# Bias, mask and modulation work rearranged at the start of a two-layer decoder trunk

**Trace summary.** How to read it: one execution, slowest core, us unless ns; L and a number is a source line. 1 busy time by engine, 2 the same in 40 slices (tenths; PEclk the granted TensorE clock), 3 DMA queues, 4 the chain that set the end, 5 groups by cost and what they waited for, 6 DMA issues and landing times.

```text
span 1413.8 us, 18510 instructions
## 1 busy us (share of the span) xinstructions
PE 1349.3 (95%) x7297; PEld 1129.9 (80%) x7297; DVE 1007.9 (71%) x1475; ACT 699.8 (50%) x997; POOL 1.2 (0%) x9
## 2 busy tenths in 40 slices
PE   2799999999999999999989999999999999999997
PEld 1688887999877887888868888789987778788886
DVE  5788877487887757787756887756889767567553
ACT  2543335555667447334365333464456654644343
POOL 0000000000000000000000000000000000000000
PEclk9799999999999999999999999999999999999999
DMA  9999885654343544998828998738334455297550
GB/s 336 321 348 326 301 287 188 179 155 150 134 160 134 199 149 156 336 312 302 292 90 286 306 305 298 263 96 239 127 136 170 135 169 189 81 322 252 179 178 30
DMA packets 211078, 304.48 MB, mean 215 GB/s; under 512 B 12039, under 2 KB 145935, under 8 KB 210992
## 3 DMA queue, kind: packets, MB, share of 16 engines
q1 hardware_dynamic: 208024, 300.68, 63.3%
q10 hardware_dynamic: 2968, 2.62, 0.6%
HBM read 302.19 MB, written 1.07 MB: 215 GB/s over the span
## 4 chain that ended last, share of the span: by engine, by line
PE 83%; DVE 7%; ACT 4%; issue 3%; DMA 2%; SPq 1%; ACTq 0%; DVEq 0%
PE ps L1382 24%; PE ps L1384 24%; PE ps L1383 24%; ACT w_hi L606 2%; PE ps L1578 2%; DMA arena<-in_ada_w 1%; PE ps L1479 1%; DVE w_lo L897 1%; PE ps L1395 1%; PE ps L1550 1%; PE ps L1791 1%; PE ps L1599 1%; DVE arena L940 1%; DVE x L985 1%; DVE arena L970 1%
## 5 line engine op out<-in xcount | busy, mean ns | idle before, releaser
L897 DVE TENSOR_TENSOR w_lo<-w_raw,w_hi 128x2048 fp32r<-128x2048 f32 x204 | 466.2, 2288 | 145.2 <-ACT w_hi L606 144.5
L606 ACT ACTIVATE w_hi<-w_raw 128x2048 fp32r<-128x2048 f32 x204 | 389.8, 1911 | 184.2 <-PE ps L1384 144.7
L1382 PE MATMUL ps<-w_hi,h_hi 128*128 128x512 f32 (+2 forms) x1056 | 410.9, 389 | 12.2 <-DVE h_lo L948 12.2
L1384 PE MATMUL ps<-w_hi,h_lo 128*128 128x512 f32 (+2 forms) x1056 | 401.0, 380 | 0.0
L1383 PE MATMUL ps<-w_lo,h_hi 128*128 128x512 f32 (+2 forms) x1056 | 400.9, 380 | 0.0
L1382 PEld LDWEIGHTS ps<-w_hi,h_hi 128*128 128x128 f32 x1056 | 200.8, 190 | 52.7 <-issue 14.9
L1384 PEld LDWEIGHTS ps<-w_hi,h_lo 128*128 128x128 f32 x1056 | 200.8, 190 | 38.1
L1383 PEld LDWEIGHTS ps<-w_lo,h_hi 128*128 128x128 f32 x1056 | 201.2, 191 | 36.9 <-issue 1.9
L1382 PE MATMUL ps<-w_hi,act_hi 128*128 128x512 f32 x480 | 189.7, 395 | 7.9 <-DVE act_lo L1031 7.9
L1384 PE MATMUL ps<-w_hi,act_lo 128*128 128x512 f32 x480 | 188.1, 392 | 0.0
L1383 PE MATMUL ps<-w_lo,act_hi 128*128 128x512 f32 x480 | 188.0, 392 | 0.0
(11 more groups left out here) (205 smaller groups left out, 1277.1 us busy)
## 6 DMA issues: line engine op xcount, KB each, us to landing
arena<-in_ada_w SPq DMA_DIRECT2D x52, 1024.0 KB, 7.6
w_raw<-in_w_in SPq DMA_DIRECT2D x104, 512.0 KB, 4.4
w_raw<-in_ffn_w_gate SPq DMA_DIRECT2D x88, 512.0 KB, 3.9
w_raw<-in_ffn_w_up SPq DMA_DIRECT2D x88, 512.0 KB, 4.9
w_raw<-in_ffn_w_down SPq DMA_DIRECT2D x88, 512.0 KB, 4.4
arena<-in_ada_w SPq DMA_DIRECT2D x40, 512.0 KB, 6.4
w_raw<-in_w_branch SPq DMA_DIRECT2D x24, 512.0 KB, 4.8
w_raw<-in_w_out SPq DMA_DIRECT2D x16, 512.0 KB, 4.0
```

The source lines that it names most:

```text
L606: act.activation(w_hi[:, u % RING, :], w_raw[:, u % RAW, :], ACT.Copy).then_inc(hi_ready, 1)
L897: dve.tensor_tensor(w_lo[:, u % RING, :], w_raw[:, u % RAW, :], w_hi[:, u % RING, :].bitcast(F32), ALU.subtract).then_inc(lo_ready, 1)
L1382: pe.matmul(out_, lh, rh, start=first, stop=False, skip_group_check=True)
L1384: return pe.matmul(out_, ll, rh, start=False, stop=last, skip_group_check=True)
```

**Old kernel.**

| what | value |
|---|---|
| time, median of three | 1416.21 us |
| the profiled execution: time / span | 1415.57 us / 1413.8 us |
| TensorE busy | 1349.3 us, 95% of the span |
| VectorE busy / ScalarE busy | 1007.9 us, 71% / 699.8 us, 50% |
| share of TensorE in the chain that ended last | 83% |
| the transfers of ScalarE's own queue (bias tables, masks, scratch): bytes | 2.62 MB of 304.48 MB |
| granted TensorE clock, mean | 0.984 of full speed |

**Computes.**

```python
def swiglu(h, w_gate, w_up, w_down):
    return (jax.nn.silu(h @ w_gate) * (h @ w_up)) @ w_down

def sandwich(x, mod, i, ln_pre, ln_post, fn, res_w):
    shift, scale, gate = mod[:, i, 0][:, None, :], mod[:, i, 1][:, None, :], mod[:, i, 2][:, None, :]
    h = rms_norm(x, ln_pre[i]) * (1 + scale) + shift
    return x + res_w * gate * rms_norm(fn(h), ln_post[i])

def reference(x, c, ...):
    c_act = jax.nn.silu(c)
    for l in range(DEPTH):                       # DEPTH = 2
        mod = (c_act @ ada_w[l] + ada_b[l]).reshape(bsz, N_SUB, 3, D_MODEL)
        x = sandwich(x, mod, 0, ...ffn 0..., FFN_RES)
        x = sandwich(x, mod, 1, ...token_mixing..., 1.0)
        x = sandwich(x, mod, 2, ...ffn 1..., FFN_RES)
```

**Change tried.** Three things are rearranged. The bias tables (two transfers) and the masks and sinks (six transfers) are issued by ScalarE's queue at the end of steps 4, 5 and 6 of the first FFN, in place of the setup. Of the 16 modulation pieces, TensorE takes numbers 3, 6, 10 and 13: it multiplies them with `c_act` spread over 64 columns (`c_wide`, written by ScalarE) and accumulates in the two PSUM banks in which `first_columns` then adds VectorE's sums; VectorE sums the other twelve. TensorE also runs six 512-column float32 products whose result nobody reads, four ahead of the second `first_columns` and two behind it. And ScalarE rounds the third weight unit between the two token tiles, not behind them.

```diff
@@ constants, regions, semaphores @@
+ON_PE = (3, 6, 10, 13)
...
+        c_wide = region(13056, KC, WIDE)
...
+        ada_on_pe = sem("ada_on_pe")
+        c_spread = sem("c_spread")
...
@@ -351,6 +355,10 @@
 
             return ((l * NSUB + s) * TOK + t) * 2 + half + 1
 
+        def taken(n, on_pe):
+
+            return sum((i in ON_PE) == on_pe for i in range(n + 1))
+
         def sums_bank(n):
 
             return MID if n % 2 == 0 else QB + 1
@@ -462,10 +470,14 @@
             sp.dma_start(buckets[0:33].rearrange("r a b -> r (a b)"), A["k_buckets"]).then_inc(setup_in[1], 16)
             sp.dma_start(rel[0:32], A["rel_bias"]).then_inc(setup_in[1], 16)
 
+            def piece_free(n):
+
+                sp.wait_ge(ada_on_pe if n in ON_PE else ada_done, taken(n, n in ON_PE))
+
             def first_modulation(n):
 
                 if n >= 4:
-                    sp.wait_ge(ada_done, n - 3)
+                    piece_free(n - 4)
                 b, k = n // KC, n % KC
                 sp.dma_start(ada_raw[:, n % 4, :],
                              A["ada_w"][0, k * P:k * P + P, b * D:b * D + D]).then_inc(ada_full[n % 4], 16)
@@ -493,7 +505,7 @@
                 if k >= 4:
                     sp.wait_ge(gate_sums, k - 3)
                 else:
-                    sp.wait_ge(ada_done, 13 + k)
+                    piece_free(12 + k)
                 sp.dma_start(ada_raw[:, k % 4, :], A["ada_w"][0, k * P:k * P + P, 2 * D:3 * D]).then_inc(ada_gate[k % 4], 16)
 
             for n in range(4, 8):
@@ -671,6 +683,22 @@
                 if s == 0:
                     hi_parts(l, k + 3)
 
+            def bias_load(i):
+
+                if i == 0:
+                    act.wait_ge(scratch_out, 16)
+                act.dma_start(bias[:, HEADS * i:HEADS * i + HEADS, :],
+                              bass.AP(tensor=A["scratch"].tensor, offset=i * 8 * 384, ap=[[1, P], [384, 8], [1, 256]])).then_inc(setup_in[2], 16)
+
+            def mask_loads():
+
+                for dst, src in ((neg_tri, "k_negtri"), (causal01, "k_causal01"), (causal_neg, "k_causalneg")):
+                    act.dma_start(dst[:, :], A[src]).then_inc(const_in, 16)
+                act.dma_start(cmp_neg[:, :, :], A["k_cmpneg"]).then_inc(const_in, 16)
+                act.dma_start(cmp_01[:, :, :], A["k_cmp01"]).then_inc(const_in, 16)
+                act.dma_start(sink[:, :, :].rearrange("p l h -> p (l h)"),
+                              A["attn_sinks"].rearrange("l h -> (l h)").unsqueeze(0).to_broadcast([P, DEPTH * HEADS])).then_inc(const_in, 16)
+
             def ffn(l, f):
                 k0 = f * (FFN_UNITS + MIX_UNITS)
                 opened = l > 0 or f > 0
@@ -695,6 +723,10 @@
 
                 for j in range(FSTEPS - 1):
                     step(j, max(3 * j, 1), lambda i: hi_parts(l, k0 + 3 * j + AHEAD + i))
+                    if not opened and j in (4, 5):
+                        bias_load(j - 4)
+                    if not opened and j == 6:
+                        mask_loads()
 
                 def next_units(i):
                     if i == 0:
@@ -781,6 +813,8 @@
             act.wait_ge(setup_dve, 1)
             act.activation(c_act[:, :], stat[:, 8:16], ACT.Silu).then_inc(setup_in[3], 1)
 
+            act.wait_ge(setup_in[3], 6)
+            act.activation(c_wide[:, :, :], c_act[:, :].unsqueeze(2).to_broadcast([P, KC, WIDE]), ACT.Copy).then_inc(c_spread, 1)
             act.wait_ge(setup_dve, 3)
             act.dma_start(A["scratch"][:, :, :].rearrange("a h n -> h a n"), vec[0:8, :, 0:384]).then_inc(scratch_out, 16)
             act.wait_ge(x_in, 16)
@@ -791,21 +825,10 @@
                 scale_x(0, 0, t)
             hi_parts(0, 0)
             hi_parts(0, 1)
-            act.wait_ge(scratch_out, 16)
-            sc = A["scratch"]
-            for i in range(2):
-                act.dma_start(bias[:, HEADS * i:HEADS * i + HEADS, :],
-                              bass.AP(tensor=sc.tensor, offset=i * 8 * 384, ap=[[1, P], [384, 8], [1, 256]])).then_inc(setup_in[2], 16)
-            for dst, src in ((neg_tri, "k_negtri"), (causal01, "k_causal01"), (causal_neg, "k_causalneg")):
-                act.dma_start(dst[:, :], A[src]).then_inc(const_in, 16)
-            act.dma_start(cmp_neg[:, :, :], A["k_cmpneg"]).then_inc(const_in, 16)
-            act.dma_start(cmp_01[:, :, :], A["k_cmp01"]).then_inc(const_in, 16)
-            act.dma_start(sink[:, :, :].rearrange("p l h -> p (l h)"),
-                          A["attn_sinks"].rearrange("l h -> (l h)").unsqueeze(0).to_broadcast([P, DEPTH * HEADS])).then_inc(const_in, 16)
             act.wait_ge(mod_made, mods_before(0, 0))
             high_h(0, 0, 0)
+            hi_parts(0, 2)
             high_h(0, 0, 1)
-            hi_parts(0, 2)
             hi_parts(0, 3)
             act.preload_act_table_set(SILU)
             for l in range(DEPTH):
@@ -1176,13 +1199,15 @@
             dve.wait_ge(setup_in[3], 6)
 
             def first_sum(n):
+                if n in ON_PE:
+                    return
                 b, k = n // KC, n % KC
                 acc = ada_acc[:, b * D:b * D + D]
                 dve.wait_ge(ada_full[n % 4], 16 * (n // 4 + 1))
                 if k == 0:
                     ins = dve.tensor_scalar(out=acc, in0=ada_raw[:, n % 4, :], scalar1=c_act[:, k:k + 1], scalar2=None, op0=ALU.mult)
                 else:
-                    dve.wait_ge(ada_done, n)
+                    dve.wait_ge(ada_done, taken(n, False) - 1)
                     ins = dve.scalar_tensor_tensor(out=acc, in0=ada_raw[:, n % 4, :], scalar=c_act[:, k:k + 1],
                                                    in1=acc, op0=ALU.mult, op1=ALU.add)
                 ins.then_inc(ada_done, 1)
@@ -1207,9 +1232,11 @@
             for n in range(14, 16):
                 first_sum(n)
             dve.wait_ge(setup_pe, 10)
-            shift(0, 0, 0)
-            gain(0, 0, KC)
-            dve.wait_ge(mod_made, mods_before(0, 0))
+            cols = [ps[:, GU + b, :].rearrange("p (c w) -> p c w", w=WIDE)[:, :, 0] for b in range(2)]
+            mods.counted(dve.tensor_tensor(modc[:, 0, 0:KC], cols[0], adab_t[:, 0:KC], ALU.add))
+            mods.done(dve.tensor_tensor(modc[:, 0, KC:2 * KC], cols[1], adab_t[:, KC:2 * KC], ALU.add))
+            mods.done(dve.scalar_tensor_tensor(out=mod_a[:, 0, :], in0=modc[:, 0, KC:2 * KC], scalar=1.0,
+                                               in1=ln_t[:, 0, 0:KC], op0=ALU.add, op1=ALU.mult))
             for t in range(TOK):
                 for q in range(2):
                     shift_quarter(0, 0, t, q)
@@ -1637,15 +1664,32 @@
                                 start=True, stop=True)
             ins.then_inc(setup_pe, 1)
 
+            def first_piece(n):
+
+                b, k = n // KC, n % KC
+                pe.wait_ge(ada_full[n % 4], 16 * (n // 4 + 1))
+                for c in range(KC):
+                    ins = pe.matmul(ps[:, GU + b, c * WIDE:c * WIDE + WIDE], ada_raw[:, n % 4, c * P:c * P + P], c_wide[:, k, :],
+                                    start=n == ON_PE[2 * b] and c == 0, stop=False, skip_group_check=True)
+                ins.then_inc(ada_on_pe, 1)
+
             def first_columns(b):
 
-                pe.wait_ge(ada_done, KC * b + KC)
+                pe.wait_ge(ada_done, taken(KC * b + KC - 1, False))
                 for c in range(KC):
                     i = b * KC + c
-                    ins = pe.matmul(ps[:, MODB, 256 + i:256 + i + WIDE], ada_acc[:, i * P:i * P + P], ones[:, :], start=True, stop=True,
-                                    skip_group_check=True)
+                    ins = pe.matmul(ps[:, GU + b, c * WIDE:c * WIDE + WIDE], ada_acc[:, i * P:i * P + P], ones[:, :],
+                                    start=False, stop=True, skip_group_check=True)
                 ins.then_inc(setup_pe, 1)
 
+            def idle_products(n):
+
+                for i in range(n):
+                    pe.matmul(ps[:, MODB, :], ident[:, :], x[:, 0, 0:512], start=True, stop=True, skip_group_check=True)
+
+            pe.wait_ge(setup_dve, 3)
+            pe.wait_ge(c_spread, 1)
+            first_piece(ON_PE[0])
             pe.wait_ge(setup_in[0], 64)
             for i in range(2):
                 pe.transpose(ps[:, 6, 64 * i:64 * i + 48], arena[0:48, 12416 + P * i:12416 + P * i + P], ident[0:48, 0:48]).then_inc(setup_pe, 1)
@@ -1654,10 +1698,16 @@
             for i in range(2):
                 pe.transpose(ps[0:DH, 6, 384 + DH * i:384 + DH * i + DH], arena[0:DH, 12928 + DH * i:12928 + DH * i + DH],
                              ident[0:DH, 0:DH]).then_inc(setup_pe, 1)
+            first_piece(ON_PE[1])
+            first_columns(0)
+            first_piece(ON_PE[2])
             for t in range(TOK):
                 h_columns(0, 0, t)
-            first_columns(0)
+            first_piece(ON_PE[3])
+            pe.wait_ge(x_in, 16)
+            idle_products(4)
             first_columns(1)
+            idle_products(2)
```

**Effect.** Faster: a run takes 0.63% less time than it did.

The changed kernel takes 1407.37 us (median of five, 1404.84 to 1409.49) against 1416.21 us before: a ratio of 0.9937, 95% interval 0.9924 to 0.9950, so 8.8 us or 0.6% faster. The profiled execution took 1408.01 us, with a span of 1406.2 us; the page now has TensorE busy for 1364.8 us (97%), of which the idle products and the four pieces are part, and a mean granted clock of 0.991.

A forecast was written before the change was run, and what follows sets the result against it. The path to the first FFN product (last modulation piece, VectorE's sum, TensorE's column sums, gain) was taken to set the end; 3.0, 1.8 and 2.5 us sum to 7.3 us, so 1408.9 us, predicted as 1409 us, range 1405 to 1413 us.

The forecast's parts named there:

- The three terms summed up: Path to the first FFN product: VectorE's sums 3.0 us, `first_columns` 1.8 us, first products' pace 2.5 us; 7.3 us together.
- VectorE's sums: Setup, 31.21 to about 42.2 us: two sums of 1.29 us and a last wait of 0.47 us go, about 3.0 us.
- The column sums: Last `first_columns` of the setup, after TensorE's long idle time: short form in place of 3.68 us, 1.8 us gained.
- The clock at the first products: First 13 FFN products: two idle products just ahead keep full clock, 3.0 us in place of 5.5 us, 2.5 us gained.
- The moved loads, later on: First FFN, transfer engines busy 0.98, TensorE throughout: buffered weights were expected to cover the 2.6 MB of moved loads.
- The rival: Moved loads delay weights by up to 8 us; with slow issues and held-up columns, kernel near 1419 us; slower: chance 0.06.
- the earlier rounding of the third unit: Start of first FFN: removes no wait of before, only keeps the third unit in time for a full-pace start.

**Why the prediction was right.**

The kernel was forecast at 1409 us, between 1405 and 1413 us, and took 1407.4 us: faster by 8.8 us where 7.3 us were summed up. The three terms summed up came out as 7.2 us, in the way that was forecast. That the whole time came so close is in part luck: a wait that stood nowhere in the forecast took 1.1 us back, and 2.7 us came from behind the first FFN, of which the forecast said nothing.

**The main cause** is the earlier and faster start of the first FFN, 6.1 us of the 8.8. It is made of three amounts in the profiles before and after. The first product starts 4.9 us earlier (48.27 to 43.37 us). Its first dozen products run at the full clock, 0.23 us apart in place of 0.43 us, which is 2.3 us. And a new wait of 1.2 us of TensorE takes 1.1 us of it back, net of a gap of before. At the first transposes of the FFN the changed kernel is 6.1 us ahead, at the last ones of that FFN 6.0 us.

**VectorE's sums**: I put 3.0 us on two sums less and a wait of 0.47 us less. The last sum ends 3.2 us earlier; a second wait, of 0.28 us, went too. With all pieces on VectorE again it ended 3.1 us later, and the gain was all but gone: 1413.2 us, a ratio of 0.9994 to the kernel before.

**The column sums**: forecast 1.8 us less (3.68 to 1.90), measured 1.7 us (to 2.00).

**The clock at the first products**: forecast 2.5 us, measured 2.3 us. The 13 products that took 5.5 us took 3.2 us, where the forecast had 3.0 us. Without the six idle products the granted clock fell to 0.50 in 4.0 us without work, the column sums took 3.65 us again and the first products came 0.43 us apart. The Trainium skill, page "TensorE: Matmul & The Clock Gate", Part 1 on the clock gate, says that the array's clock has two levels, full and half; by that page a product of 512 columns follows the one before it after 0.216 us or 0.427 us. The traces agree at half clock, with 0.427 us, and lie a little above at full clock, with 0.227 us.

**The moved loads, later on**: I expected the buffered weights to cover them. They did: TensorE has no wait from 70 to 220 us, and between the first and the last transposes of the FFN the lead changes from 6.12 to 6.01 us, with 2.6 MB more in it. The rival, that the loads delay weights there, didn't happen.

**What failed in it** were two steps that had no room in the sum. First, the loads were given only a wait of 0.47 us. Moved alone in the kernel before, they were indeed worth 0.5 us at the first transposes. But put back in the changed kernel they cost 5.2 us there (1412.2 us in all, a ratio of 0.9978): 1.75 us because the last piece lands late, 1.85 us because the fourth weight unit lands late and TensorE waits for it, and 1.6 us because the clock halves behind that wait, in the one profile taken. Second, I called the earlier rounding of the third unit a move that removes no wait of before. That is so, but it also holds down a wait that the faster start makes. With this unit rounded last again, in a single execution, TensorE waited 2.4 us in place of 1.2 us, the clock halved, and the first transposes came 2.9 us later. The wait of 1.2 us that is left stood nowhere in the forecast: VectorE splits two weight units, 4.4 us, ahead of its first product with the SiLU.

Taken out one at a time, the four parts cost 5.2, 2.7, 4.8 and 2.9 us at the first transposes, 15.6 us in sum, while all of them together bring 6.1 us. Each one that is missing lets TensorE idle and lose its clock as well. That a part is worth little while another one holds the start back is shown for the loads alone, with 0.5 us by themselves and 5.2 us out of the whole; the other three were not tried by themselves. In the whole time only the loads and the pieces on TensorE show clear of the scatter: without the idle products the kernel took 1407.8 us, and with the third unit rounded last, in one execution, 1407.8 us too.

**The rest, 2.7 us, is explained in part.** Half of it is a wait. Eight profiles were taken: of the kernel before, of the changed kernel twice, and of five variants. At the mixer's start TensorE waited 1.4 us for an eviction of VectorE in the kernel before, 1.5 us in the kernel with the loads moved alone, 0.4 us with all pieces on VectorE, and not at all in the other five profiles. From the last transposes of the first FFN to the first scores of the mixer the kernel before took 56.7 us and the changed one, run once more, 55.4 us. In its first profile the changed kernel took 56.9 us there, because the granted clock fell to half near 230 us. Behind the eviction stands a weight unit: ScalarE waited 8.3 us for it to land in the kernel before, and 6.9 and 7.0 us in the changed one. No run changed anything there, so what ties this to the setup stays open.

The other half has the size of one more such fall of the clock. Behind the mixer's first scores all eight profiles do the same work, and their times go by the stretches at half clock that the trace records there: 1120.0 and 1120.1 us with four, 1121.4 and 1121.6 us with five, 1122.9 and 1123.0 us with six (both profiles of the changed kernel), 1124.7 us with seven (the kernel before), and 1125.3 us with six, one of them twice as long. That is 1.5 us for each. Nothing shows that the change has a part in their number; it differs between kernels that do the same there.

**What to carry to other kernels.**

When a setup stage has several nearly equal limits, the parts of a remedy can't be priced one by one: take each out of the finished kernel and look at a landmark just behind the stage. Count the stretches at half clock before you compare whole times: here each was worth 1.5 us. Ask of every faster start what it will wait for next; here it was the third and the fourth weight unit. Idle products helped here where they ended right before the work they were for, and not where they ended 7.7 us ahead of it.

**What the runs showed of the hardware that was not expected.**

The eight column products of a piece took 3.65 us near 10 us and 2.00 us near 33 us, while the profile gives a granted clock of 1.00 for both stretches. Timeline and stretches of the changed kernel:

```profile
10.32 3.65 PE L1672 MATMUL ps<-arena 128*128 128x64 f32 x16 [3.30 <-DMA arena<-in_ada_w]
...
32.88 2.00 PE L1672 MATMUL ps<-arena 128*128 128x64 f32 x16 [0.35 <-DMA arena<-in_ada_w]
```
```profile
10.00:20.00 10.00, 6.96 (x32) 6.33 (x32) 4.70 (x5) 4.06 (x7) 0.00 (x0) 1.00 1.05 371
...
30.00:36.00 6.00, 5.65 (x34) 4.74 (x33) 5.90 (x4) 1.91 (x1) 0.00 (x0) 1.00 0.89 316
```

The trace's record of the clock has its first entry at 31.8 us, and ahead of it the profile prints 1.00. The pace changes at that moment: the matrix instructions of 128 rows and 64 or 128 columns start 0.21 us apart up to 31.6 us and 0.11 us apart from 31.8 us on. So from 10 us until then TensorE ran at the pace of half clock, and the mean granted clock counts that stretch as full. Early in a program the pace of equal instructions says more than the printed clock. The Trainium skill, page "TensorE: Matmul & The Clock Gate", section "Seeing it yourself", warns that the clock events in traces of this chip have been seen to be unreliable. In this case the printed 1.00 was wrong ahead of the record's first entry, with 3.65 us against 2.00 us. Behind it record and pace agree where both were read, as with 0.50 and 0.43 us from product to product without the idle products.

A wait of 1.17 us of TensorE left its clock up, waits of 2.4 and 3.0 us at the same place were followed by some eight products at half pace. But the length of the wait alone doesn't decide. At the end of the first FFN TensorE waits 2.14 us in both profiles of the changed kernel. Timeline, first profile and second:

```profile
229.20 0.47 PE L1409 MATMUL ps<-w_hi,act_hi 128*128 128x512 f32 x1 [2.14 <-DVE act_lo L1054]
...
230.15 0.63 PE L1409 MATMUL ps<-w_hi,act_hi 128*128 128x512 f32 x1
```
```profile
228.70 0.47 PE L1409 MATMUL ps<-w_hi,act_hi 128*128 128x512 f32 x1 [2.14 <-DVE act_lo L1054]
...
229.47 0.39 PE L1409 MATMUL ps<-w_hi,act_hi 128*128 128x512 f32 x1
```

The clock fell behind the first and stayed up behind the second. What else matters was not tried.
